# Up projection of a hybrid decoder layer: the own tokens as two column tiles of 64 in place of four of 32

**Profiler page.** One profiled execution on the slowest core, in us unless ns is written; L12 is line 12 of the kernel. 1 busy time (PEld: TensorE's weight loads), 2 busy tenths in 40 slices (PEclk: granted clock), 3 DMA queues, 4 the chain that ended last, 5 costly groups with the idle time before them and its releaser, 6 DMA issues.

```text
span 411.6 us, 6315 instructions; the slowest of 8 cores (406.5 to 411.6 us)
## 1 busy us (share of the span) xinstructions
PE 381.0 (93%) x2388; PEld 263.8 (64%) x2388; DVE 268.1 (65%) x579; ACT 161.5 (39%) x332; POOL 63.5 (15%) x68
## 2 busy tenths in 40 slices
PE   5879999899999999999799899999999999999982
PEld 2556888678888888777687676884454444446320
DVE  2965899887578566998967978856565134444202
ACT  3722545342262445675648436751252110112000
POOL 2410012215502150043800213000000000000000
PEclk9898999989999999999989969999999999999997
DMA  7999533033063113666541999006999999999971
GB/s 203 310 345 334 196 104 102 0 103 99 5 202 104 52 54 114 210 196 197 169 139 50 293 354 322 4 2 187 306 346 342 341 349 344 345 341 303 339 295 25
DMA packets 13323, 83.61 MB, mean 203 GB/s; under 512 B 1579, under 2 KB 1963, under 8 KB 3821
## 3 DMA queue, kind: packets, MB, share of 16 engines
q1 hardware_dynamic: 13293, 83.21, 61.9%
HBM read 82.94 MB, written 0.26 MB: 202 GB/s over the span
## 4 chain that ended last, share of the span: by engine, by line
PE 62%; DVE 23%; DMA 8%; ACT 3%; issue 2%; SPq 0%; DVEq 0%; ACTq 0%
PE acc L937 9%; DMA ring_xw<-wstream_in 6%; PE acc L511 5%; PE gb L941 4%; DVE w_l L1339 4%; DVE w_l L1346 4%; PE acc L457 4%; PE acc L459 4%; PE acc L458 4%; PE acc L487 4%; PE acc L488 4%; PE acc L489 4%; PE gb L657 3%; PE gb L674 2%; DMA x_in<-xT_in 2%
## 5 line engine op out<-in xcount | busy, mean ns | idle before, releaser
L975 ACT CAST w_h<-ring 128x512 fp32r<-128x512 f32 x132 | 80.1, 619 | 82.1 <-PE acc L459 39.3
L1339 DVE TENSOR_TENSOR w_l<-ring,w_h 128x512 fp32r<-128x512 f32 x66 | 50.5, 765 | 18.4 <-ACT w_h L975 18.0
L1346 DVE TENSOR_TENSOR w_l<-ring,w_h 128x512 fp32r<-128x512 f32 x66 | 50.2, 760 | 12.6 <-ACT w_h L975 12.5
L457 PE MATMUL acc<-xg_h,w_h 128*128 128x512 f32 x112 | 47.6, 425 | 2.1 <-DVE w_l L1339 2.1
L487 PE MATMUL acc<-w_h,xw_h 128*128 128x512 f32 x96 | 44.5, 464 | 4.4 <-DVE w_l L1339 4.4
L459 PE MATMUL acc<-xg_h,w_l 128*128 128x512 f32 x112 | 44.9, 400 | 0.0
L458 PE MATMUL acc<-xg_l,w_h 128*128 128x512 f32 x112 | 44.7, 399 | 0.0
L1295 POOL TENSOR_TENSOR olev<-lt,msk 128x256 f32<-128x256 f32 x24 | 24.0, 1006 | 131.7 <-DVE lt L1503 80.1
L488 PE MATMUL acc<-w_l,xw_h 128*128 128x512 f32 x96 | 39.2, 409 | 0.0
L489 PE MATMUL acc<-w_h,xw_l 128*128 128x512 f32 x96 | 39.1, 407 | 0.0
L937 PE MATMUL acc<-ring,r 128*32 128x512 f32 (+1 forms) x256 | 35.9, 569 | 0.0
(11 more groups left out here) (343 smaller groups left out, 707.3 us busy)
## 6 DMA issues: line engine op xcount, KB each, us to landing
ring<-wstream_in SPq DMA_DIRECT2D x58, 1024.0 KB, 16.7
ring_k<-wstream_in SPq DMA_DIRECT2D x8, 1024.0 KB, 21.4
ring_rows<-wstream_in SPq DMA_DIRECT2D x4, 1024.0 KB, 16.3
ring_xw<-wstream_in SPq DMA_DIRECT2D x4, 1024.0 KB, 22.0
x_in<-xT_in SPq DMA_DIRECT2D x4, 512.0 KB, 8.8
ring<-wstream_in SPq DMA_DIRECT2D x2, 512.0 KB, 9.3
msk<-masks_in SPq DMA_DIRECT2D x1, 832.0 KB, 18.3
cst<-consts_in SPq DMA_DIRECT2D x1, 384.0 KB, 12.7
```

What stands on the lines that cost most here:

```text
L457: pe.matmul(o, wh, xh, start=start, stop=False)
L975: act.copy(w_h[place(p)][:, piece_half(hf)], piece_raw(p, hf)).then_inc(sig["hi_ok"], 1)
L1339: dve.tensor_tensor(w_l[place(p)][:, c], piece_raw(p, 0), w_h[place(p)][:, c].bitcast(F32), ALU.subtract)\
L1346: dve.tensor_tensor(w_l[place(p)][:, c], piece_raw(p, 1), w_h[place(p)][:, c].bitcast(F32), ALU.subtract)\
```

**Old kernel.**

| | us |
|---|---|
| Median of 3 runs | 412.61 (411.87 to 414.87) |
| The profiled execution: its time, and the span of its slowest core | 413.4, 411.6 |
| Spans of the eight cores | 406.5 to 411.6 |
| Core 0, up projection (314 to 380 us): length, TensorE busy | 66.00, 66.00 |
| The same stretch: granted TensorE clock, DMA busy share, GB/s | 1.00, 1.00, 337 |
| Core 0, from 380 us on: TensorE idle for weights of the projection down | 2.1 |
| Core 3 (span 411.5), the same | 1.1 |

**Computes.**

```python
def causal_dwconv(x, w):            # here with 3 taps: a token needs the 2 before it
    ...

def conv_glu_ffn(xn, w_up, conv_ffn, w_down):
    h = causal_dwconv(xn @ w_up, conv_ffn)
    gate, up = jnp.split(h, 2, axis=-1)
    return (jax.nn.silu(gate) * up) @ w_down
```

**Change tried.** The own tokens of a step go as two column tiles, one for each side, that hold all 64 tokens, in place of four that hold 32. What is computed, the sums and where they lie are the same. The halo is left as it was.

```diff
-                    for j in range(4):
-                        t = HALO + j % 2 * HALF
-                        pe.matmul(own[HALF * j:HALF * (j + 1), 0:n], r32[:, k, t:t + HALF], w[j // 2],
-                                  start=k == 0, stop=k == KT - 1)
+                    for j in range(2):
+                        pe.matmul(own[OWN * j:OWN * (j + 1), 0:n], r32[:, k, HALO:], w[j], start=k == 0, stop=k == KT - 1)
                     for j in range(4):
                         c = j % 2 * (n // 2)
                         mm = pe.matmul(halo[HALF * j:HALF * (j + 1), 0:n // 2], r32[:, k, 0:HALF], w[j // 2][:, c:c + n // 2],
```

**Predicted.** TensorE, busy for all 66 us of the up projection with weights streaming at full DMA share, was taken as the bound; 10.0 us of switches less 1.1 to 2.1 us of waits gave about 8.4 us more: 421.0 us, range 414.5 to 425.5.

**After the run.** Change in run time: +2.6%.

The changed kernel takes 423.31 us (median of 4, 422.73 to 424.87), the kernel before 412.24 us beside it (411.76 to 414.87): a ratio of 1.0265, interval 1.0219 to 1.0312, so 11.1 us more (9.0 to 12.9). The two profiled executions took 422.9 and 413.4 us; their slowest cores have spans of 421.1 us (core 1) and 411.6 us (core 0).

A forecast was written before the change was run, and what follows sets the result against it.

The forecast's parts named there:

- Half as many instructions for the own tokens save no time: Up projection: the own tokens' instructions halve but not their time, 0.43 us a pass before, 0.44 with two tiles of 64.
- 83 changes of shape are added: Up projection: 48 switches from own to halo, one per step, and 35 back at the 47 borders between steps.
- Each costs 0.12 us, 10.0 us in all: Up projection: each switch of tile shape opens a TensorE gap of 0.12 us, 10.0 us for 83, on the path.
- 1.1 to 2.1 us are hidden behind waits for weights: Projection down: waits for weights of 1.1 to 2.1 us vanish and absorb that much of the added TensorE time.
- DMA has slack: Weight transfers: DMA has slack for the later end, since buffers are requested some 22 us before they land.
- The sum: Whole kernel: 10.0 us of switches less 1.1 to 2.1 us of vanished waits moves the end about 8.4 us, to 421.0.
- The strongest way to no slowdown: Up projection: switches between 32 and 64 wide are hidden, time stays at 412.6 us; chance of within 1% was 0.17.

**Why the prediction was right, with one term too small.**

The main cause: the own products, now 64 wide, stand next to halo products that stayed 32 wide, and TensorE pays 0.145 us at each of the 83 places where the shape changes, 12.0 us in the up projection (78.2 us for 66.2). With the own and halo products both 64 wide the stage is back at 66.2 us on the cores with full clock; with the halo alone made 64 wide it takes 78.1 us (both leave out half of the halo sums and stream for the same time). The kernel went from 412.24 to 423.31 us.

Point by point:

- *Half as many instructions for the own tokens save no time.* It held. A pass over 512 columns takes 0.43 us with four tiles of 32, and with two of 64 wherever 64-wide passes follow each other (with the own products of four steps in a row, 349.43 to 349.86 us).
- *83 changes of shape are added.* The count held: 35, 18 and 0 changes, made by running the own products of two or of four steps before their halo products, or by giving both products one width, moved the stage to 71.3, 69.1 and 66.2 us.
- *Each costs 0.12 us, 10.0 us in all.* This is the term that was mis-sized: it measured 0.145 and 12.0 us. The prediction read only the gap in front of the first product of the new shape (0.13 and 0.11 us in the kernel before; 0.10 and 0.12 us in the changed one). Behind the gap, that product itself hands over late, by 0.05 us for a 64-wide pass and 0.02 to 0.03 us for a 32-wide one. The trace before had this too: after a full-size product an own pass took 0.45 us to the next (341.01 to 341.46) in place of 0.43, on core 0:

```profile
341.01 0.62 PE L937 MATMUL acc<-ring_xw,r 128*32 128x512 f32 x2
...
341.46 0.60 PE L937 MATMUL acc<-ring_xw,r 128*32 128x512 f32 x2
```

The Trainium skill, page "TensorEngine Tiling (Array Packing)", section "Key Properties", says that changing the tiling mode drains the engine; the traces agree: the next pass starts 0.10 to 0.13 us late, also between two column widths over the same 128 rows, and no weights are loaded ahead across the border.

- *1.1 to 2.1 us are hidden behind waits for weights.* The mechanism held, the size was slightly more: the projection down fell from 24.1 to 21.6 us on the slowest cores, 2.5 us. The waits had been read from recorded ends, as the view gives them, and are longer from start to start; core 3, with 1.1 us so read, took 23.1 us. On core 2, which had not waited (21.6 us before), nothing was hidden, but its span was 407.4 us, not among the longest.
- *DMA has slack.* It held: the weights kept coming at 337 GB/s through the longer stage, with no wait for them behind it. That pieces landed some 22 us after their request did not show the slack, as the DMA share was already 1.00; after the change the median piece landed after 16.8 us in place of 21.7, as the transfers gained on a slower TensorE.
- *The sum.* +8.4 us was forecast (10.0 less 1.6), and the profiles show 12.0 - 2.5 = 9.5 us; the timed medians say 11.1 us (interval 9.0 to 12.9). The forecast of 421.0 us is 2.3 us short of 423.31. The larger cost per change adds 2.0 us and the larger hiding takes back 0.9, so the two misreadings partly cancelled, which was luck. The other 1.6 us lie between the profiled pair and the medians, less 0.4 for a median before that came out at 412.24 in place of 412.61; no trace shows a cause for them.
- *The strongest way to no slowdown, changes between 32 and 64 being hidden,* is refuted: in the changed kernel their gaps are 0.10 and 0.12 us, about those of 0.13 and 0.11 us that the kernel before has in front of a full-size product and of the next stage.

What is not settled: how the 0.145 us divides between the old shape's passes running out and the weight load of 0.11 to 0.14 us that could not run ahead. No run here separates them.

**What to carry to other kernels.**

Fewer and wider column tiles did not stream faster: two tiles of 64 take the same 0.43 us over 512 columns as four of 32. What counts is the neighbour: before changing the width of one product in a loop, count how often its shape will meet another one, and price each meeting (here 0.145 us); if mixed widths are needed, run several steps of one width before the other, which here took the up projection from 78.2 to 69.1 us. Read such costs from start to start and not from the busy share, which was full in both kernels. A stage in which TensorE and DMA are both full passes on nearly all of what TensorE loses, here 9.5 of 12.0 us; what it would give back if TensorE were faster was not run.

**What the hardware showed that was not expected.**

Four variants (own and halo both 64 wide, the halo alone 64 wide, the changed kernel grouped by two and by four steps) ran on one chip, which granted TensorE a lower clock in some stretches. In the profile with both products 64 wide, the stretch from 316 to 374 us, full of TensorE work with no gap on all cores, shows these lines, core 0 and then core 6 (length, busy times, granted clock, DMA share, GB/s):

```profile
316.00:374.00 58.00, 58.00 (x394) 29.28 (x392) 22.02 (x73) 8.05 (x19) 0.00 (x0) 1.00 1.00 343
...
316.00:374.00 58.00, 58.00 (x349) 27.03 (x347) 19.70 (x66) 7.41 (x18) 0.00 (x0) 0.93 1.00 338
```

Cores 4 to 7 were granted 0.93 to 0.95 there, and their up projection took 70.0 to 70.7 us for 66.2. These are means over pieces at full clock and pieces at 0.81, which is neither full speed (2.4 GHz) nor half (1.2 GHz); TensorE was busy throughout, as on core 4:

```profile
342.00:349.00 7.00, 7.00 (x48) 3.40 (x48) 2.16 (x7) 1.36 (x3) 0.00 (x0) 1.00 1.00 353
350.00:353.80 3.80, 3.80 (x24) 1.80 (x22) 2.33 (x7) 0.31 (x1) 0.00 (x0) 0.81 0.95 328
```

On the same chip the kernel with 83 changes of shape (own 32, halo 64) had 1.00 on all eight cores in this stretch; this is core 6:

```profile
316.00:374.00 58.00, 58.00 (x450) 16.96 (x446) 17.11 (x58) 6.89 (x17) 0.00 (x0) 1.00 1.00 342
```

All four variants were granted 0.81 already ahead of this stage, between 281 and 304 us, on cores 2 to 7 (with the halo alone 64 wide, core 2 had 0.81 from 287 to 301 us and core 0 had 1.00). That delays the start of the up projection, and part of that chip's longer times lies there.

The kernel before, on that chip, took 418.0 us with its cores at a mean clock of mostly 0.96 over the whole run, and on another chip 413.1 us at 0.98; the kernels with 83 changes had 0.97 on that chip and 0.98 on the other. This would explain why 12 us in the up projection moved the end by 1.6% on the one chip (the halo alone 64 wide) and by 2.6% on the other (the changed kernel), why the kernel with 35 changes lost only 0.3%, and why the one with 18 lost nothing: what the gaps cost, the kernel without gaps partly lost in clock. It is argued and not shown, since the one trace of the kernel before, of an execution of 413.4 us, has no stretch at 0.81.
